# One weight split moved behind the first half's activations at each hand-over of a 12-stage transformer kernel

### What is the reference?

```python
def _rmsnorm(h, g):
    hf = h.astype(jnp.float32)
    hf = hf * lax.rsqrt(jnp.mean(hf * hf, axis=-1, keepdims=True) + NORM_EPS)
    return hf.astype(h.dtype) * g

def _ffn_sublayer(h, mod, g_pre, g_post, w_in, w_out):
    shift, scale, gate = mod
    u = _modulate(_rmsnorm(h, g_pre), shift, scale)
    a, b = jnp.split(u @ w_in, 2, axis=-1)
    y = (jax.nn.silu(a) * b) @ w_out
    return h + MACARON_W * gate * _rmsnorm(y, g_post)
```

### What does the change do?

In the hand-over of stages 5 to 11 the split of the third weight slot is issued after half 0's activations have been copied (`part_act` on ScalarE) and subtracted (`part_dve` on VectorE), instead of before. The number and the sizes of the instructions stay the same.

```diff
@@ def hand_over_act(s):
             post_square(s - 1, 0, 0, 1, wait_taken=True)
             post_take_root(s - 1, 0, 0)
             stat_act(s, 0, 0)
+            part_act(s, 0, 0)
             highs(begins[s] + 2)
-            part_act(s, 0, 0)
             post_square(s - 1, 0, 1, 0)
             post_square(s - 1, 0, 1, 1)
             post_take_root(s - 1, 0, 1)
@@ def hand_over_dve(s):
             post_average(s - 1, 0, 0)
             post_add(s - 1, 0, 0)
             stat_dve(s, 0, 0)
+            part_dve(s, 0, 0)
             rests(begins[s] + 2)
-            part_dve(s, 0, 0)
             post_scale(s - 1, 0, 1, 0, 2)
             post_scale(s - 1, 0, 1, 1, 2)
             post_average(s - 1, 0, 1)
```

### What does the profiler show before the change?

One profiled execution on the slowest core, in us unless ns is written; L12 is line 12 of the kernel. 1 busy time (PEld: TensorE's weight loads), 2 busy tenths in 40 slices (PEclk: granted clock), 3 DMA queues, 4 the chain that ended last, 5 costly groups with the idle time before them and its releaser, 6 DMA issues.

```text
span 2919.2 us, 36154 instructions
## 1 busy us (share of the span) xinstructions
PE 2803.4 (96%) x14096; PEld 2321.4 (80%) x14096; DVE 1937.4 (66%) x2518; ACT 1469.8 (50%) x2208; POOL 137.2 (5%) x132
## 2 busy tenths in 40 slices
PE   5999999989999999999999999999899999998999
PEld 4887888857888888888897788888688888896787
DVE  7778786676778788775554654655665555696654
ACT  4454454386445454544554744444554444476543
POOL 0000000000000000000040000000000000193000
PEclk9999999999999999999999999999999999999999
DMA  8567674305667687885562265555345555550553
GB/s 321 206 219 290 229 252 159 116 1 187 244 238 274 231 261 256 276 285 185 183 233 91 73 211 188 193 188 188 125 173 188 202 185 185 178 174 14 196 186 130
DMA packets 100553, 562.74 MB, mean 193 GB/s; under 512 B 20256, under 2 KB 20768, under 8 KB 43936
## 3 DMA queue, kind: packets, MB, share of 16 engines
q1 hardware_dynamic: 100384, 560.43, 55.0%
HBM read 559.30 MB, written 1.09 MB: 192 GB/s over the span
## 4 chain that ended last, share of the span: by engine, by line
PE 81%; DVE 6%; ACT 4%; DMA 3%; POOL 3%; issue 3%; SPq 0%; DVEq 0%; POOLq 0%; ACTq 0%
PE banks L359 24%; PE banks L361 24%; PE banks L360 24%; PE banks L845 2%; POOL od_glu L2068 1%; POOL normed L2064 1%; DVE w_rest L346 1%; ACT w_high L336 1%; DVE ada_terms L432 1%; DMA post_mod<-post_scale 1%; PE banks L801 1%; DMA ada_tiles<-in_w_ada 1%; DVE ada_terms L390 1%; PE banks L1550 1%; PE banks L1282 1%
## 5 line engine op out<-in xcount | busy, mean ns | idle before, releaser
L346 DVE TENSOR_TENSOR w_rest<-w_raw,w_high 128x2048 fp32r<-128x2048 f32 x426 | 975.1, 2291 | 531.1 <-ACT w_high L336 530.0
L336 ACT ACTIVATE w_high<-w_raw 128x2048 fp32r<-128x2048 f32 x426 | 810.8, 1907 | 234.5 <-PE banks L361 200.4
L359 PE MATMUL banks<-w_high,u_parts 128*128 128x512 f32 (+1 forms) x2160 | 826.7, 383 | 21.8 <-DVE u_parts L739 13.1
L361 PE MATMUL banks<-w_high,u_parts 128*128 128x512 f32 (+1 forms) x2160 | 815.2, 377 | 0.0
L360 PE MATMUL banks<-w_rest,u_parts 128*128 128x512 f32 (+1 forms) x2160 | 814.0, 377 | 0.0
L359 PEld LDWEIGHTS banks<-w_high,u_parts 128*128 128x128 f32 x2160 | 408.5, 189 | 95.7 <-DVE w_rest L346 15.1
L361 PEld LDWEIGHTS banks<-w_high,u_parts 128*128 128x128 f32 x2160 | 408.0, 189 | 76.3
L360 PEld LDWEIGHTS banks<-w_rest,u_parts 128*128 128x128 f32 x2160 | 408.8, 189 | 70.9
L359 PE MATMUL banks<-w_high,gated_high 128*128 128x512 f32 x968 | 379.2, 392 | 4.0 <-DVE w_rest L346 3.3
L361 PE MATMUL banks<-w_high,gated_rest 128*128 128x512 f32 x968 | 377.0, 389 | 0.0
L360 PE MATMUL banks<-w_rest,gated_high 128*128 128x512 f32 x968 | 376.8, 389 | 0.0
(11 more groups left out here) (291 smaller groups left out, 2728.5 us busy)
## 6 DMA issues: line engine op xcount, KB each, us to landing
w_raw<-in_w_ffn_in SPq DMA_DIRECT2D x242, 1024.0 KB, 4.9
w_raw<-in_w_ffn_out SPq DMA_DIRECT2D x121, 1024.0 KB, 4.9
ada_tiles<-in_w_ada SPq DMA_DIRECT2D x128, 512.0 KB, 4.9
w_raw<-in_w_mix SPq DMA_DIRECT2D x54, 1024.0 KB, 4.9
w_raw<-in_w_mix_out SPq DMA_DIRECT2D x22, 1024.0 KB, 4.8
ada_first<-in_w_ada SPq DMA_DIRECT2D x7, 1024.0 KB, 16.9
post_gain_row<-post_mod SPq DMA_DIRECT2D x10, 512.0 KB, 6.8
na_bias<-in_na_bias SPq DMA_DIRECT2D x1, 4096.0 KB, 14.7
```

The source lines that it names most:

```text
L336: act.activation(w_high(g)[:, 0:n], raw[:, g % RING, 0:n], ACT.Copy).then_inc(w_hi_ready, 1)
L346: nc.vector.tensor_tensor(w_rest(g)[:, 0:n], raw[:, g % RING, 0:n], w_high(g)[:, 0:n].bitcast(F32), ALU.subtract).then_inc(w_lo_ready, 1)
L359: nc.tensor.matmul(ps, hi_a, hi_b, start=first_, stop=False)
L361: return nc.tensor.matmul(ps, lo_a, hi_b, start=False, stop=last_)
```

### How fast was the old version?

| | before |
|---|---|
| time, median of 3 (lowest to highest) | 2920.36 us (2913.12 to 2921.05) |
| profiled execution, its own time | 2921.05 us |
| its span | 2919.2 us |
| TensorE matmul busy | 2803.4 us (96%) |
| VectorE busy | 1937.4 us (66%) |
| ScalarE busy | 1469.8 us (50%) |
| mean granted TensorE clock | 0.992 |
| DMA, mean over the span | 193 GB/s |
| chain that ended last | PE 81%, DVE 6%, ACT 4%, DMA 3%, POOL 3%, issue 3% |

### What was predicted before the run?

TensorE, busy 96% of the span, was taken to set the end; 9.5 us in five feed-forward and 5.8 us in two mixer hand-overs, less a little returned, left about 15 us: 2935 us, range 2928 to 2939.

### Did it help?

The edit cost 0.69% of the run time.

| | before | after |
|---|---|---|
| median (lowest to highest), 6 runs each | 2919.74 us (2913.12 to 2924.12) | 2943.39 us (2934.11 to 2945.91) |
| ratio, 95% interval | | 1.0069 [1.0056, 1.0083] |
| profiled execution, its own time | 2921.05 us | 2944.26 us |
| its span and mean granted clock | 2919.2 us, 0.992 | 2942.4 us, 0.988 |
| TensorE matmul busy | 2803.4 us | 2816.7 us |

The kernel became slower by 0.69%, about 20 us. The order of TensorE's instructions is the same in both kernels; on ScalarE and VectorE only the split and the first half's pair changed places, seven times.

What follows compares the result with a forecast made beforehand.

Steps and rivals of the forecast that it cites:

- the instructions cost nothing in the old place and delay the second half by 2.9 us in the new one: Third-slot split, 1.90 us ScalarE and 2.29 us VectorE: hidden behind TensorE's output products before; moved, second half's gain product starts 2.9 us later.
- 1.9 us of it shows in each feed-forward hand-over and 2.9 us in each mixer one: New TensorE idle time before second-half transposes: 1.9 us in five feed-forward hand-overs, 2.9 us in two mixer ones without slack.
- the first normed piece at 1861.0 less TensorE ready at 1859.19: Feed-forward hand-over: second half's first normed piece there near 1861.0, TensorE ready for transposes at 1859.19; about 1.9 us idle claimed.
- The forecast of 15.3 us, or 15 after something is given back: All seven hand-overs: 9.5 us feed-forward plus 5.8 us mixer, 15.3 us; about 15 us, 0.5%, after the small return.
- the earlier subtraction of the first half gives something back: VectorE, first half's subtraction no longer behind the split's rest: at most 0.3 us back for each mixer.
- The step that failed: Summing the seven hand-overs' new idle time, about 15 us, as the whole cost, with no term for TensorE's clock.

### Why was the prediction right in direction and too low in size?

**The main cause.** The split of the third weight slot had stood in a place where ScalarE and VectorE were idle, and was moved to one where the chain of the second half needs both. Its two instructions run in series, 1.9 us on ScalarE and 2.3 us on VectorE, ahead of that half's gain product (L539), the first step of the norms whose rows TensorE transposes. It starts 2.8 us late in six of the seven hand-overs and 2.6 us late in the one to stage 8. TensorE waits for that half's normed rows, and the seven hand-overs became 14.1 us longer together. That is the larger part of the 20 us. Unused work of about the same length (1.96 and 2.14 us) in the same place, with the split left where it was, gave hand-overs of the same length within 0.02 us and a mean span that was longer by the same 18.3 us; so it is the place on the chain that costs, and not the weights.

**That the instructions cost nothing in the old place and delay the second half by 2.9 us in the new one: right.** Measured 2.80 us. The Trainium skill, in "PSUM — Partial Sum Buffer", section "Engine vs sequencer instructions", calls the queues of ScalarE and VectorE strictly first in, first out; the trace agrees, as VectorE is seen idle for 1.00 us ahead of the split's subtraction, while it waits for ScalarE's copy, with the gain product behind it.

**That 1.9 us of it shows in each feed-forward hand-over and 2.9 us in each mixer one: right within 0.5 us.** Measured 1.8 us in four of the feed-forward stages, 1.4 in stage 5, where more of the 2.8 us was slack, and 2.8 us in both mixer stages. Part of the gap is in the forecast's own figures: the first normed piece at 1861.0 less TensorE ready at 1859.19 is 1.8 us, not 1.9. The forecast of 15.3 us, or 15 after something is given back, stands against 14.1. In the mixer stages half of the wait came at another instruction than forecast: 1.39 us at the second chunk's first matmul, which waits for the gain product, and 1.13 us at the transposes, in the hand-over to stage 7. The sum comes out nearly the same, as both wait for the same chain.

**That the earlier subtraction of the first half gives something back: as good as nothing.** TensorE's first products in stage 7 began 2.70 us after the first half's transposes instead of 2.81, but the second half ended the wait anyway.

**The step that failed: nothing was put down for TensorE's clock.** The sum took the hand-overs' idle time as the whole cost, with products at the speed of the kernel before, and so gave 2935 us, at most 2939; measured were 2943.39 us in the median. Over 23 executions each, the mean granted clock was 0.9888 with the change and 0.9913 without, so (1 - clock) x span grew from 25.5 to 33.0 us, by 7.5. Not all of that is time: between the 23 executions of the unchanged kernel the span grew by 0.67 us for each us of this shortfall (straight line through them; between the 23 of the changed kernel 0.59), which makes it an estimated 5 us. 14.1 + 5 = 19 us, against 18.3 between the mean spans and 20 by the ratio.

That idle time at a hand-over lowers the clock was tested by making more of it. With the new order and, behind it, the unused work in the five feed-forward hand-overs, the hand-overs grew by 19.7 us, the clock fell to 0.9855, and the mean span grew by 29.3 us: 9.6 us beyond the hand-overs, where 16.1 us of new shortfall at 0.67 give 10.8. In the hand-over to stage 9 of that kernel TensorE was busy for 1.15 of 5 us, and in the next 5 us the granted clock was 0.66, between its levels of 2.4 GHz (1.00) and 1.2 GHz (0.50); it had been 1.00 in the kernel before. The clock dropped behind the first transposes of stages 6, 8 and 11 in the same way (0.83, 0.83 and 0.66 from 10 to 20 us behind them, 1.00 before). The unused work is not the reason: with it in all seven hand-overs, and the order of before, the clock was 0.9888 as with the change. The Trainium skill says in "TensorE: Matmul & The Clock Gate", section "What's actually happening", that the engine's clock stands at one of these two levels and drops to the lower when it is idle. The trace agrees with the direction.

The loss doesn't follow the amount of idle time, though. With only VectorE's part of the split moved the hand-overs grew by 6.3 us, and the clock was 0.9888 over 12 executions and the mean span 12.1 us longer: as much clock lost as with the whole change.

**What stays open.** How much of the changed kernel's clock loss is due to which hand-over. In its one trace no low-clock stretch lies in the hand-overs to stages 6, 8, 9 and 11; those that it has more than the trace before lie in stages 5, 7 and 10 and in some stages ahead of the change. With only the feed-forward hand-overs changed, stage 10 lost 3.5 us to a low-clock stretch although its own hand-over was the old one. With only the mixer hand-overs changed, stages 7 and 10 were at most 0.2 us longer in the trace behind their hand-overs, and stage 5 took 1.6 us longer behind an old hand-over. So single traces don't settle it. With only the two mixer hand-overs changed, the clock over 12 executions was 0.9893; with only the five others, 0.9908 over 5, too few to tell from 0.9913. Whether a mere shift in time, without new idle time, would also move the clock was not run; so the direction is shown, and the 5 us is an estimate. The median of the six runs also came out high: the mean of the 23 executions is a span of 2938.1 us, some 2 us less than their time, so about 2940 us, only 1 us above the forecast's upper end of 2939.

### What carries over to other kernels?

Find for a movable instruction the stretch in which its engines have nothing else to do; if it goes behind an urgent instruction that wasn't waiting for it, it only moves onto the chain of the next urgent one. Price such a move as the delay of that next chain, minus the time that the waiting engine still has work of its own: 2.8 us minus 1.0 of slack in the feed-forward hand-overs here, minus nothing in the mixer ones. And where the bounding engine is TensorE, add something for the clock to every new idle stretch: here mostly 0.3 to 0.5 us for each us by which the hand-overs grew, and 0.9 us where VectorE's part alone was moved.

### What did the runs show of the hardware that I had not expected?

- Idle time of TensorE was paid for more than once. Growth in the hand-overs and growth of the mean span were 14.1 and 18.3 us with the change, 6.3 and 12.1 with VectorE's part alone, 10.2 and 15.4 with the split and the unused work in the two mixer hand-overs, 19.7 and 29.3 with both in the five others.
- The low-clock stretch can lie well behind the idle time, or come without any that is new: with the change TensorE ran full from some 15 us after stage 10's first transposes, and the clock averaged 0.80 in the 25 us that began 25 us after them. With only the feed-forward hand-overs changed it was 0.50 over 5 us of stage 10, behind a hand-over that was the old one.
- Executions of one and the same kernel differ in their clock: the unchanged one from 0.988 to 0.993, with spans from 2914.5 to 2927.3 us. A change of 0.1% in such a kernel needs many executions.
